# First recurrence head: logarithms and sigmoids between the copies of the value units

## The edit

The scalar engine's list before the first head is reordered. The same instructions are in it, none is added or left out. The rounding of stage 2's weights (split_t(1)), which stood between the copies of units 3 and 4, now stands after the copy of unit 7. The lists of the other engines are unchanged.

```diff
                 act.activation(lbw[:, :, :], lbw[:, :, :], ACT.Exp).then_inc(s_a, 1)
-                for u in range(UNITS):
+                copy_out(0, 0)
+                round_stage(act, c, 1)
+                for u in range(1, 5):
                     copy_out(u, 0)
-                    if u == 0:
-                        round_stage(act, c, 1)
-                    if u == 3:
-                        split_t(1)
                 ln_f(0)
+                copy_out(5, 0)
                 ln_q(0)
                 sigmoid_q(0)
                 sigmoid_f(0)
+                copy_out(6, 0)
+                copy_out(7, 0)
+                split_t(1)
                 decays(0)
+                copy_out(8, 0)
                 from_start(0)
                 factor(0, 0)
+                copy_out(9, 0)
                 factor(1, 0)
+                copy_out(10, 0)
+                copy_out(11, 0)
                 for h in range(GH):
                     head(h)
```

## What the kernel has to compute

```python
h = rms_norm(x, norm1_g[l]) * (1 + scale1) + shift1
proj = h @ w_in[l]
aq, ak, av, af, hq, hf, hi, hg = jnp.split(proj, split_at, axis=-1)
...
lb = lower_bounds[l].reshape(HGRN_HEADS, 1, HGRN_EXPAND)
forget = lb + (1 - lb) * jax.nn.sigmoid(split_heads(hf, HGRN_HEADS).astype(f32))
ho = hgrn2_chunkwise(jax.nn.silu(split_heads(hq, HGRN_HEADS).astype(f32)), 1 - forget,
                     split_heads(hi, HGRN_HEADS).astype(f32), jnp.log(forget))
ho = rms_norm(ho, hgrn_out_g[l].reshape(HGRN_HEADS, 1, HGRN_HEAD_V)) * jax.nn.silu(split_heads(hg, HGRN_HEADS).astype(f32))
```

## Where the time went without the edit

| | us |
|---|---|
| median of three runs | 1454.49 |
| the profiled execution's own time | 1453.38 |
| its span | 1451.7 |
| PE busy in the span | 1254.6 (86%) |
| DVE (VectorE) busy | 872.6 (60%) |
| ACT (scalar engine) busy | 602.7 (42%) |
| POOL (GpSimd) busy | 162.8 (11%) |

### Its profile

How to read it: one execution, slowest core, us unless ns; L and a number is a source line. 1 busy time by engine, 2 the same in 40 slices (tenths; PEclk the granted TensorE clock), 3 DMA queues, 4 the chain that set the end, 5 groups by cost and what they waited for, 6 DMA issues and landing times. The chain is left out here.

```text
span 1451.7 us, 19238 instructions
## 1 busy us (share of the span) xinstructions
PE 1254.6 (86%) x6615; PEld 1056.3 (73%) x6616; DVE 872.6 (60%) x1282; ACT 602.7 (42%) x889; POOL 162.8 (11%) x151
## 2 busy tenths in 40 slices
PE   5495989898879899899889689936999999999994
PEld 2294989897868778688666578825787888888883
DVE  6606677777645546654746244466896566655893
ACT  5424545453433434533524012213674454444671
POOL 0121030202000000000000000000222121111221
PEclk9698999998989989899755699955999999999997
DMA  8321020302031021102130333335997797777884
GB/s 324 100 59 29 1 73 1 87 1 59 1 117 59 15 88 59 58 8 95 59 130 1 90 109 126 113 124 199 342 364 244 249 329 231 231 231 231 303 318 101
DMA packets 106776, 194.48 MB, mean 134 GB/s; under 512 B 8120, under 2 KB 40912, under 8 KB 106720
## 3 DMA queue, kind: packets, MB, share of 16 engines
q1 hardware_dynamic: 99312, 166.98, 32.8%
q0 software_dynamic: 7408, 26.74, 7.3%
HBM read 171.15 MB, written 22.56 MB: 133 GB/s over the span
## 5 line engine op out<-in xcount | busy, mean ns | idle before, releaser
L202 PE MATMUL ps<-wh,hTh 128*128 128x384 f32 x256 | 92.9, 363 | 21.4 <-DVE ss L1289 16.2
L1420 PE MATMUL ps<-kT,qT 66*128 66x512 f32 (+2 forms) x192 | 91.7, 601 | 0.8 <-ACT qT L1229 0.8
L1447 PE MATMUL ps<-raw,pT 128*128 128x64 f32 x576 | 90.1, 317 | 0.0
L1447 PEld LDWEIGHTS ps<-raw,pT 128*128 128x128 f32 x576 | 89.1, 239 | 0.0
L1787 DVE TENSOR_TENSOR low_g<-raw_g,high_g 128x1024 fp32r<-128x1024 f32 x64 | 74.1, 1220 | 24.9 <-ACT high_g L1782 24.1
L204 PE MATMUL ps<-wh,hTl 128*128 128x384 f32 x256 | 88.8, 347 | 0.0
L203 PE MATMUL ps<-wl,hTh 128*128 128x384 f32 x256 | 88.7, 347 | 0.0
L1787 DVE TENSOR_TENSOR low_d<-raw_d,high_d 128x1024 fp32r<-128x1024 f32 x64 | 74.0, 1220 | 18.8 <-ACT high_d L1782 18.8
L1367 DVE TENSOR_TENSOR ps<-ps,causal 128x128 f32<-128x128 f32 x64 | 19.2, 300 | 104.6 <-PE ps L1420 101.4
L1782 ACT CAST high_g<-raw_g 128x1024 fp32r<-128x1024 f32 x64 | 62.3, 1047 | 47.0 <-PEq L1824 34.6
L2202 PE MATMUL ps<-high_d,ah 128*128 128x512 f32 x184 | 75.4, 410 | 6.9 <-DVE low_d L1787 6.9
(11 more groups left out here) (374 smaller groups left out, 3210.1 us busy)
## 6 DMA issues: line engine op xcount, KB each, us to landing
raw_g<-in_w_gate_dram SPq DMA_DIRECT2D x16, 2048.0 KB, 10.4
raw_u<-in_w_up_dram SPq DMA_DIRECT2D x16, 2048.0 KB, 11.6
raw_d<-in_w_down_dram SPq DMA_DIRECT2D x16, 2048.0 KB, 14.7
wada<-in_w_ada_dram SPq DMA_DIRECT2D x10, 2048.0 KB, 17.7
wraw<-in_w_in_dram SPq DMA_DIRECT2D x28, 512.0 KB, 5.3
xt<-in_x_dram SPq DMA_DIRECT2D x4, 1024.0 KB, 8.2
wraw<-in_w_out_dram SPq DMA_DIRECT2D x8, 512.0 KB, 3.9
oxt<-in_x_dram SPq DMA_DIRECT2D x8, 512.0 KB
```

Of the source, the lines that this page charges most:

```text
L202: pe.matmul(out, c["hTh"][:, k, tile], wh, start=(k == 0), stop=False)
L1420: last = pe.matmul(scores(i)[:, n0:n1], qT[:, i * P:(i + 1) * P], kT[:, n0:n1], start=True, stop=True)
L1447: last = pe.matmul(ps[:, 6, i * DH:(i + 1) * DH], pT[:, q % 4, kb % 4], v[:, kb], start=(kb == 0), stop=(kb == i))
```

## On the chip

The kernel now needs 0.83% less time.

| | before | after |
|---|---|---|
| median, us | 1454.85 (4 runs, 1452.56 to 1456.48) | 1442.61 (4 runs, 1439.75 to 1445.43) |
| ratio of the runs | | 0.9917, 95% interval 0.9893 to 0.9941 |
| span of the profiled execution, us | 1451.7 | 1438.1 |
| PE busy, us | 1254.6 (86%) | 1254.8 (87%) |
| ACT busy, us | 602.7 | 601.7 |

The account below looks back on a forecast made before the run. The prediction took TensorE's one wait of 15.8 us for kend, behind a serial chain, as the removable time. 15.8 - 3 + 1.3 = 14, less 1, gives 13 us gained: 1441.5 us, range 1437.5 to 1446.5.

Parts of the forecast that it names:

- at most 15.8 us of wait removed: Before the first head, TensorE's single wait for kend: starting the chain after unit 4 takes away at most 15.8 us.
- 3 us of stall: Over the last units, copies of units 8 and 9 behind decays and first factor, GpSimd's slowing included: about 3 us lost.
- 1.3 us of clock: In the 4 us after the wait, granted clock was 0.68; the gain on the path is 4 x 0.32 = 1.3 us.
- 1 us further on: Beyond the wait for kend: small losses further on, 1 us taken off the gain of 14.
- The change removes none of the work: The serial chain of logarithms, sigmoids and decays: its work all stays, only its start moves to after unit 4.
- kend ready at about 107 to 110: End of the chain: the keys' tile can be ready about 107 to 110, before the last unit ends.
- the warning row: Profile row cited for the stall: a 512-column product took 2.90 us beside GpSimd instead of the usual 0.7.
- An earlier start carries on: From 132 to 180 us TensorE is busy throughout at full clock, so an earlier start was to carry on.

## Review

### Why the prediction was right

The forecast was 1441.5 us in a range of 1437.5 to 1446.5: at most 15.8 us of wait removed, less 3 us of stall, plus 1.3 us of clock, less 1 us further on. The kernel took 1442.61 us. The direction, the mechanism and the total held; the stall and the loss further on were sized too small. That the median came within 1.1 us of the forecast is in part luck: the forecast gained 13 us, the traces carry 10.7 us to the end of the recurrence, and the medians differ by 12.2 us with an interval of 8.6 to 15.6. A unit below is one of the twelve groups of 24 matmuls of a head's projection, each copied out by the scalar engine before TensorE may start the one after the next; kend is the keys' tile that TensorE waits for.

**The main cause.** The order before made TensorE wait 15.8 us, once, for the keys' tile, while logarithms, sums and decays ran in series behind the last of twelve units. They needed units 0 to 3 alone. Begun after unit 4 they run under TensorE's matmuls, and the wait is gone. Two runs show that this is the cause: with the chain begun after unit 8 instead, the wait was 7.4 us, 8.4 less than before, and the next head's first unit came 8.3 us earlier (the whole kernel 1446.68 us against 1453.81); with only the rounding of the next stage's weights moved to its new place, the wait stayed 15.8 us and the time 1454.25 us, a ratio of 0.9999 (0.9989 to 1.0009).

**The change removes none of the work: held, and it adds none.** Copies stand among logarithms and exponentials, and the scalar engine still loads two tables of 1283 ns between 90 and 118 us, as before. The Trainium skill, in "ScalarE: Activation LUTs", section "Table sets: the hidden batching unit", says that cheap functions such as copy are in every set, so a copy asks for no load of its own; the trace agrees, with none before any of the copies.

**kend ready at about 107 to 110: just outside.** It was ready at 110.52, still well ahead of the last unit, whose copy started at 116.42. The missing time is GpSimd beside VectorE, the next point.

**About 3 us of stall over the last units: mis-sized, 4.6 measured.** The forecast took the copies behind the decays and the first factor as the cause, and put GpSimd's slowing of VectorE inside the same 3 us. In the order of after it came on top. From the copy of unit 4 to that of unit 11 took 20.30 us before and 24.90 after. With the rounding put back between units 3 and 4 it took 21.92: the order of the copies costs 1.62 us, GpSimd's work beside the chain 2.98. The second part is visible in two operations: VectorE's subtraction took 3.24 us instead of 1.23, its product on kend 2.19 instead of 1.22, and 2.01 + 0.97 = 2.98. The forecast held the warning row, a VectorE product of 2.90 us beside GpSimd instead of 0.7 (0.69 at 130.64 in the same trace, a row that the forecast did not show), but didn't lay the moved rounding against VectorE's chain in time; the rounding ended near 102.6, GpSimd worked from 101.69 to 109.44, and VectorE's chain ran from 99 to 110.5. With the copies of units 8 and 9 moved ahead of the decays instead, 2.5 of the 4.6 us came back, and the kernel took 1437.03 us. The two remedies overlap, 2.98 + 2.5 being more than 4.6: GpSimd's delay reaches TensorE through the copies that stand behind VectorE.

**1.3 us of clock: held, 1.5 measured.** The first row is before, the second after: TensorE's transposes of kend.

```profile
127.53 1.97 PE L1054 MATMUL ps<-ident,kend 128*128 128x128 f32 x8 [15.76 <-DVE kend L809]
116.22 1.03 PE L1060 MATMUL ps<-ident,kend 128*128 128x128 f32 x8
```

From their start to the copy of the next head's unit 0 took 135.66 - 127.53 = 8.13 us before, at a clock of 0.68 from 128 to 132 us. The same matmuls took 122.86 - 116.22 = 6.64 us after, at 1.00. Counted against the copy of unit 11, the transposes start 127.53 - 111.81 = 15.72 us behind it before and 0.20 us ahead of it after, 15.9 us gained. The sum at this point is 15.9 - 4.6 + 1.5 = 12.8, which is the lead that the timelines show.

**An earlier start carries on, less 1 us: mis-sized on the way.** The lead, counted from the copy of unit 4, is 12.81 us at the next head's units 0 and 1. At the output of the last head it is 10.66 (394.92 - 91.52 = 303.40 against 405.57 - 91.51 = 314.06). Of the 2.1 us lost, 1.2 lie between the two output halves of head 0 (the lead falls from 12.66 to 11.48) and 0.5 between those of head 1 (from 11.33 to 10.81). Ahead of the output of head 0 TensorE waits 4.2 us for VectorE in both kernels. The stretches of after there (us: length; busy us of PE, PEld, DVE, ACT and POOL; granted clock; DMA share, GB/s):

```profile
176.00:180.00 4.00, 2.46 (x21) 2.15 (x19) 3.71 (x6) 0.46 (x2) 0.00 (x0) 1.00 0.90 253
180.00:183.00 3.00, 0.24 (x1) 0.27 (x2) 2.41 (x4) 2.03 (x2) 0.00 (x0) 0.84 0.00 0
183.00:189.00 6.00, 6.00 (x30) 6.00 (x31) 0.00 (x0) 0.60 (x1) 0.00 (x0) 0.51 0.01 3
189.00:191.00 2.00, 2.00 (x17) 1.88 (x16) 0.86 (x1) 1.49 (x2) 0.00 (x0) 1.00 0.00 0
```

and the same place before:

```profile
191.00:194.00 3.00, 0.39 (x4) 0.26 (x3) 3.00 (x6) 1.14 (x2) 0.00 (x0) 1.00 0.43 110
194.00:197.00 3.00, 1.44 (x7) 1.47 (x8) 1.21 (x2) 0.97 (x1) 0.00 (x0) 0.74 0.02 5
197.00:199.00 2.00, 2.00 (x12) 2.00 (x12) 0.00 (x0) 0.00 (x0) 0.00 (x0) 0.53 0.00 0
199.00:203.00 4.00, 4.00 (x32) 3.78 (x31) 1.22 (x1) 2.60 (x4) 0.00 (x0) 1.00 0.00 0
```

After the same wait the clock stays near 0.5 for 6 us of matmuls in one kernel and for some 3 in the other. Between the two output halves (the starts of the two squares that the scalar engine takes) lie 2.96 us after and 1.78 before. The order of work there is the same. In the four other kernels the interval was 1.78 us (chain begun after unit 8), 2.09 (rounding put back), 2.13 (copies of units 8 and 9 moved) and 2.24 (only the rounding moved, which gains nothing), so it does not follow the gain; what decides it was not tested, and each figure comes from one execution.

**From there to the end.** The spans of the two profiled executions differ by 13.6 us, more than the 10.7 at the end of the recurrence. The instructions behind that point are the same in every kernel here, yet that stretch took 1046.1 us in before, 1043.2 in after, and 1041.7 to 1049.3 in the four other profiled executions. So one execution can gain or lose several us there, as the runs of one kernel show too (after spread over 5.7 us, before over 9.7 in 19 runs). Whether the change has a part in it is left open.

### What to carry to other kernels

Where an engine both empties another's buffers and runs a serial chain, start the chain when its own inputs are there and let the emptying go on between its links: the gain is the wait that it hides, and it can be taken in doses. Then ask of each copy what stands ahead of it in the same list. A copy behind a wait on a third engine passes that wait to TensorE as soon as the buffers are full, so copies go ahead of such waits. And lay work that moves along, such as a rounding that sets GpSimd going, against the chain in time: here putting the rounding back where it was took away 3.0 of the 4.6 us of stall.

### What the runs showed of the hardware

VectorE and GpSimd did not share evenly, they took turns. GpSimd's two subtractions take 2.40 us each with VectorE idle. In after the first ran from 101.69 for 4.44 us, beside VectorE's scan, which ended at 103.93 with its usual 2.29 us. VectorE's subtraction, begun at 103.97, ended 1.08 us after GpSimd's first operation did (107.21 against 106.13); GpSimd's second then ended at 109.44, 2.23 us after VectorE's subtraction; and VectorE's product ended at 110.52, again 1.08 us after GpSimd. Each operation takes about its own length (2.20 and 2.23 us against 2.40, 1.08 against 1.22), counted from the end of the other engine's. The Trainium skill, in "SBUF — State Buffer", section "SBUF: two separate sides", says that the port pair which the two engines share is an exclusive lock, held for the whole instruction by whichever starts first, while the other blocks; for a VectorE instruction with two inputs in SBUF this holds against a GpSimd one that reads SBUF. The instructions here are of these kinds, and the trace agrees, with the times just given.

TensorE's clock stayed at 1.00 in after through stops of 0.17, 2.25 and 1.34 us, fell in and behind waits of 15.8 and 7.4 us, and in one place behind a wait of 4.2 us stood near 0.5, which is the lower of its two levels (1.2 against 2.4 GHz), for 6 us while TensorE was busy throughout. In before the same stood near 0.5 for some 3 us behind the same wait.
